# New offsets for the low and high halves of a decoder step's moving rows in SBUF

### What does this kernel compute?

```python
def _layer(x, conv_buf, pool_buf, pos, ...):          # cut
    h = x + 0.5 * _swiglu(_rmsnorm(x, norm_ffn1), w1g, w1u, w1d)     # D_FF = 5632
    u = _rmsnorm(h, norm_mix)
    b_gate, c_gate, v, z_pool, g_conv, g_pool = jnp.split(u @ w_in, SPLITS, axis=-1)
    conv_y, conv_state = _short_conv(c_gate * v, conv_buf, conv_w)
    y_conv = (b_gate * conv_y) @ w_conv_out
    pooled, pool_state = _multiscale_pool(z_pool, pool_buf, pos)     # windows 2, 4, 8, 16
    y_pool = jnp.einsum('blgc,gcd->blgd', pooled, w_pool_group).reshape(b, L, D_MODEL) * pool_scale
    h = h + (jax.nn.sigmoid(g_conv) * y_conv + jax.nn.sigmoid(g_pool) * y_pool) @ w_o
    return h + 0.5 * _swiglu(_rmsnorm(h, norm_ffn2), w2g, w2u, w2d), conv_state, pool_state
```

### What was edited?

High rows of both kinds lose their shift. Low rows are placed 64, 32, 128 and 192 bytes past the high rows' offset (projection rows, by chunk) and 64, 64, 32 and 32 bytes (product rows). The weight slots get a stride and shifts of their own, but the stride is the chunk and all shifts are 0, so weights stay where they were. Every reader and writer of a row takes its place from the same helper. Shifts are in words of 4 bytes.

```diff
--- before.py
+++ after.py
@@ -35,8 +35,8 @@
 SAMP = SEQS * STEPS
 T = META + SEQ + SAMP
 ROW = 384
-X_SHIFT = (0, 16, 32, 48)
-HID_SHIFT = (0, 0, 16, 16)
+XH_SHIFT, XL_SHIFT = (0, 0, 0, 0), (16, 8, 32, 48)
+HH_SHIFT, HL_SHIFT = (0, 0, 0, 0), (16, 16, 8, 8)
 LIVE = SEQ + SAMP
 CONV_PAST = 2
 CV = CONV_PAST + LIVE
@@ -47,6 +47,8 @@
 CHUNK = 1024
 RAW = 4
 SLOTS = 4
+SLOT = CHUNK
+WH_SHIFT, WL_SHIFT = (0, 0, 0, 0), (0, 0, 0, 0)
 PROJ = 4
 SPREAD = 8
 
@@ -172,8 +174,8 @@
         hid_hi = sb("hid_hi", [P, 4 * ROW + 64], F32R)
         hid_lo = sb("hid_lo", [P, 4 * ROW + 64], F32R)
         raw = sb("raw", [P, RAW, CHUNK])
-        w_hi = sb("w_hi", [P, SLOTS, CHUNK], F32R)
-        w_lo = sb("w_lo", [P, SLOTS, CHUNK], F32R)
+        w_hi = sb("w_hi", [P, SLOTS * SLOT], F32R)
+        w_lo = sb("w_lo", [P, SLOTS * SLOT], F32R)
         acc = sb("acc", [P, 2, KD, LIVE])
         ta = sb("ta", [P, 4, T])
         tb = sb("tb", [P, 4, T])
@@ -192,14 +194,31 @@
         ones = sb("ones", [P, P])
         bank = [ctx.enter_context(nc.psum_tensor(f"bank{b}", [P, 512], F32)) for b in range(8)]
 
-        def x_row(x, k, first):
-
-            at = k * ROW + X_SHIFT[k // 4]
-            return x[:, at + first:at + T]
-
-        def hid_row(x, t, width):
-            at = t * ROW + HID_SHIFT[t]
-            return x[:, at:at + width]
+        def x_hi(k, first):
+
+            at = k * ROW + XH_SHIFT[k // 4]
+            return xn_hi[:, at + first:at + T]
+
+        def x_lo(k, first):
+            at = k * ROW + XL_SHIFT[k // 4]
+            return xn_lo[:, at + first:at + T]
+
+        def g_hi(t, width):
+            at = t * ROW + HH_SHIFT[t]
+            return hid_hi[:, at:at + width]
+
+        def g_lo(t, width):
+            at = t * ROW + HL_SHIFT[t]
+            return hid_lo[:, at:at + width]
+
+        def slot_hi(slot, first=0, last=CHUNK):
+
+            at = slot * SLOT + WH_SHIFT[slot]
+            return w_hi[:, at + first:at + last]
+
+        def slot_lo(slot, first=0, last=CHUNK):
+            at = slot * SLOT + WL_SHIFT[slot]
+            return w_lo[:, at + first:at + last]
 
         yconv, ypool = acc[:, 0], acc[:, 1]
         acc_flat = acc[:].rearrange("p a k t -> p (a k t)")
@@ -384,10 +403,10 @@
             hid, spr, p = Tally(hid_lo_done), Tally(spread_done, KD), Tally(p_done)
             LOW, HIGH = (0, 1, 2, 3), (4, 5, 6, 7)
 
-            def three_passes(out, slot, cols, x_hi, x_lo, start, stop):
-                pe.matmul(out, w_hi[:, slot, cols], x_hi, start=start, stop=False)
-                pe.matmul(out, w_hi[:, slot, cols], x_lo, start=False, stop=False)
-                return pe.matmul(out, w_lo[:, slot, cols], x_hi, start=False, stop=stop)
+            def three_passes(out, slot, col, hi, lo, start, stop):
+                pe.matmul(out, slot_hi(slot, col, col + P), hi, start=start, stop=False)
+                pe.matmul(out, slot_hi(slot, col, col + P), lo, start=False, stop=False)
+                return pe.matmul(out, slot_lo(slot, col, col + P), hi, start=False, stop=stop)
 
             def project(n, banks, first_token, norm=None, between=None):
 
@@ -404,8 +423,8 @@
                         for t, b in enumerate(banks):
                             col = kk * 256 + t * P
                             last = three_passes(bank[b][:, 0:T - first_token], (n + c) % SLOTS,
-                                                slice(col, col + P), x_row(xn_hi, k, first_token),
-                                                x_row(xn_lo, k, first_token), k == 0, k == KD - 1)
+                                                col, x_hi(k, first_token), x_lo(k, first_token),
+                                                k == 0, k == KD - 1)
                     last.then_inc(used, 1)
 
             def spread(n, banks, width, tiles, first, last, ready):
@@ -419,8 +438,7 @@
                 for m, b in enumerate(banks):
                     for kk, k in enumerate(tiles):
                         col = kk * 512 + m * P
-                        ins = three_passes(bank[b][:, 0:width], n % SLOTS, slice(col, col + P),
-                                           hid_row(hid_hi, k, width), hid_row(hid_lo, k, width),
+                        ins = three_passes(bank[b][:, 0:width], n % SLOTS, col, g_hi(k, width), g_lo(k, width),
                                            first and kk == 0, last and kk == 1)
                     if last and m < 3:
                         ins.then_inc(bank_full, 1)
@@ -649,7 +667,7 @@
 
                 act.wait_ge(loaded[n % RAW], ch.loaded(n))
                 act.wait_ge(used, ch.count(n + 1))
-                act.activation(w_hi[:, n % SLOTS, :], raw[:, n % RAW, :], ACT.Copy).then_inc(hi_done, 1)
+                act.activation(slot_hi(n % SLOTS), raw[:, n % RAW, :], ACT.Copy).then_inc(hi_done, 1)
 
             def chunk_used(n):
 
@@ -683,7 +701,7 @@
                     act.wait_ge(hid_done, hid.at(1))
                     hid.up()
                     x = ta[:, t, 0:width] if src is None else src[:, t % 2, 0:width]
-                    act.activation(hid_row(hid_hi, t, width), x, ACT.Copy).then_inc(hid_hi_done, 1)
+                    act.activation(g_hi(t, width), x, ACT.Copy).then_inc(hid_hi_done, 1)
 
             def square(norm, k):
                 if k >= 4:
@@ -694,7 +712,7 @@
 
             def hi_of_tile(norm, gain, k):
 
-                act.activation(x_row(xn_hi, k, first_of(norm)), h[:, k, first_of(norm):T], ACT.Copy,
+                act.activation(x_hi(k, first_of(norm)), h[:, k, first_of(norm):T], ACT.Copy,
                                scale=vecs[:, gain + k:gain + k + 1]).then_inc(xt_hi, 1)
 
             def square_tiles(norm, spread_before, q):
@@ -904,8 +922,8 @@
                     return
 
                 dve.wait_ge(hi_done, ch.count(n + 1))
-                dve.tensor_tensor(w_lo[:, n % SLOTS, :], raw[:, n % RAW, :],
-                                  w_hi[:, n % SLOTS, :].bitcast(F32), ALU.subtract).then_inc(lo_done, 1)
+                dve.tensor_tensor(slot_lo(n % SLOTS), raw[:, n % RAW, :],
+                                  slot_hi(n % SLOTS).bitcast(F32), ALU.subtract).then_inc(lo_done, 1)
 
             def chunk_used(n):
 
@@ -950,16 +968,16 @@
                     dve.wait_ge(hid_hi_done, hh.at(1))
                     hh.up()
                     x = ta[:, t, 0:width] if src is None else src[:, t % 2, 0:width]
-                    dve.tensor_tensor(hid_row(hid_lo, t, width), x, hid_row(hid_hi, t, width).bitcast(F32),
+                    dve.tensor_tensor(g_lo(t, width), x, g_hi(t, width).bitcast(F32),
                                       ALU.subtract).then_inc(hid_lo_done, 1)
 
             def lo_of_tile(norm, gain, k):
 
 
                 dve.wait_ge(xt_hi, KD * norm + k + 1)
-                dve.scalar_tensor_tensor(out=x_row(xn_lo, k, first_of(norm)), in0=h[:, k, first_of(norm):T],
+                dve.scalar_tensor_tensor(out=x_lo(k, first_of(norm)), in0=h[:, k, first_of(norm):T],
                                          scalar=vecs[:, gain + k:gain + k + 1],
-                                         in1=x_row(xn_hi, k, first_of(norm)).bitcast(F32),
+                                         in1=x_hi(k, first_of(norm)).bitcast(F32),
                                          op0=ALU.mult, op1=ALU.subtract).then_inc(xn_done, 1)
 
             def add_square(norm, k):
```

### What does the profiler show before the change?

One profiled execution on the slowest core, in us unless ns is written; L12 is line 12 of the kernel. 1 busy time (PEld: TensorE's weight loads), 2 busy tenths in 40 slices (PEclk: granted clock), 3 DMA queues, 4 the chain that ended last, 5 costly groups with the idle time before them and its releaser, 6 DMA issues.

```text
span 2810.1 us, 47809 instructions
## 1 busy us (share of the span) xinstructions
PE 2795.5 (99%) x18725; PEld 2792.4 (99%) x18725; DVE 1540.5 (55%) x2166; ACT 1051.7 (37%) x1283; POOL 12.3 (0%) x22
## 2 busy tenths in 40 slices
PE   9999999999999999999999999999999999999998
PEld 8999999999999999999999999999999999999998
DVE  6555455554555585555555555575555555555555
ACT  5333333333333353333333334363333333333334
POOL 0000000000000000000000000000000000000000
PEclk9999999999999999999999999999999999999999
DMA  6444444444444445444444444454444444444443
GB/s 195 150 143 142 135 148 142 142 142 142 142 142 142 134 136 157 150 143 141 157 141 157 150 149 142 149 157 150 150 149 149 149 149 149 149 149 149 149 149 105
DMA packets 347877, 412.27 MB, mean 147 GB/s; under 512 B 13040, under 2 KB 283504, under 8 KB 347447
## 3 DMA queue, kind: packets, MB, share of 16 engines
q1 hardware_dynamic: 347264, 410.24, 46.4%
q0 software_dynamic: 560, 1.32, 0.2%
HBM read 408.42 MB, written 3.32 MB: 147 GB/s over the span
## 4 chain that ended last, share of the span: by engine, by line
PE 98%; ACT 1%; DVE 0%; issue 0%; DMA 0%; SPq 0%; ACTq 0%; DVEq 0%
PE bank L388 33%; PE bank L390 33%; PE bank L389 33%; DMA acc<-in_x_sample 0%; ACT tb L692 0%; ACT w_hi L652 0%; PE bank L636 0%; SPq L293 0%; DVE tok L979 0%; DVE w_lo L907 0%; DVE xn_lo L960 0%; ACT h L711 0%; DVE h L1076 0%; PE bank L610 0%; ACT acc L733 0%
## 5 line engine op out<-in xcount | busy, mean ns | idle before, releaser
L907 DVE TENSOR_TENSOR w_lo<-raw,w_hi 128x1024 fp32r<-128x1024 f32 x772 | 943.9, 1226 | 1043.3 <-ACT w_hi L652 1042.2
L652 ACT ACTIVATE w_hi<-raw 128x1024 fp32r<-128x1024 f32 x772 | 814.5, 1057 | 1351.5 <-PE bank L390 1350.8
L388 PE MATMUL bank<-xn_hi,w_hi 128*128 128x320 f32 (+2 forms) x4224 | 1317.1, 312 | 2.9 <-DVE xn_lo L960 2.9
L390 PE MATMUL bank<-xn_hi,w_lo 128*128 128x320 f32 (+2 forms) x4224 | 1315.9, 312 | 0.0
L389 PE MATMUL bank<-xn_lo,w_hi 128*128 128x320 f32 (+2 forms) x4224 | 1315.0, 311 | 0.0
L388 PEld LDWEIGHTS bank<-xn_hi,w_hi 128*128 128x128 f32 x4224 | 792.9, 188 | 3.3 <-issue 3.3
L389 PEld LDWEIGHTS bank<-xn_lo,w_hi 128*128 128x128 f32 x4224 | 794.9, 188 | 0.0
L390 PEld LDWEIGHTS bank<-xn_hi,w_lo 128*128 128x128 f32 x4224 | 793.0, 188 | 0.0
L388 PE MATMUL bank<-hid_hi,w_hi 128*128 128x320 f32 (+1 forms) x1952 | 607.4, 311 | 0.3 <-issue 0.3
L390 PE MATMUL bank<-hid_hi,w_lo 128*128 128x320 f32 (+1 forms) x1952 | 607.2, 311 | 0.0
L389 PE MATMUL bank<-hid_lo,w_hi 128*128 128x320 f32 (+1 forms) x1952 | 605.5, 310 | 0.0
(11 more groups left out here) (109 smaller groups left out, 493.6 us busy)
## 6 DMA issues: line engine op xcount, KB each, us to landing
raw<-in_w_ffn_gate SPq DMA_DIRECT2D x176, 512.0 KB, 3.5
raw<-in_w_ffn_up SPq DMA_DIRECT2D x176, 512.0 KB, 3.5
raw<-in_w_ffn_down SPq DMA_DIRECT2D x176, 512.0 KB, 3.6
raw<-in_w_in SPq DMA_DIRECT2D x176, 512.0 KB, 3.5
raw<-in_w_conv_out SPq DMA_DIRECT2D x32, 512.0 KB, 3.9
raw<-in_w_o SPq DMA_DIRECT2D x32, 512.0 KB, 3.7
raw<-in_w_pool_group SPq DMA_DIRECT2D x4, 512.0 KB, 4.3
out<-acc SPq DMA_DIRECT2D x8, 256.0 KB, 3.0
```

Of the source, the lines that this page charges most:

```text
L388: pe.matmul(out, w_hi[:, slot, cols], x_hi, start=start, stop=False)
L390: return pe.matmul(out, w_lo[:, slot, cols], x_hi, start=False, stop=stop)
L652: act.activation(w_hi[:, n % SLOTS, :], raw[:, n % RAW, :], ACT.Copy).then_inc(hi_done, 1)
L907: dve.tensor_tensor(w_lo[:, n % SLOTS, :], raw[:, n % RAW, :], w_hi[:, n % SLOTS, :].bitcast(F32), ALU.subtract).then_inc(lo_done, 1)
```

### How fast was the old version?

| | before |
|---|---|
| median of 3 runs | 2812.11 us |
| profiled execution, its own time | 2811.87 us |
| its span | 2810.1 us |
| TensorE busy | 2795.5 us (99%), 18725 matmuls |
| VectorE, ScalarE busy | 1540.5 us (55%), 1051.7 us (37%) |
| mean DMA rate | 147 GB/s |
| granted TensorE clock | 0.999 |

### What was predicted before the run?

TensorE's chain of waits was taken to bound the kernel; 2812 us minus 3 at best, or plus 3 if FFN1's excess doubles, gave likeliest 2811 us, range 2790 to 2822.

### Did it help?

The kernel needs nearly the same time, 0.47% less.

The changed kernel takes 2799.11 us (median of 4 runs, 2798.72 to 2800.05) against 2812.14 us (4 runs) for the kernel before in the same comparison: ratio 0.9953, 95% interval 0.9942 to 0.9965, 13.0 us or 0.47% faster. The profiled execution took 2799.0 us with a span of 2797.2 us, 12.9 us under the span before; the granted clock is 0.999 in both.

What follows compares the result with a forecast made beforehand.

Steps and rivals of the forecast that it cites:

- What bounds the kernel: Whole kernel: TensorE has 98% of the span, a third per pass; only a matmul's start to start time matters.
- the 13 ns beside the columns: All stages: beside its columns (133.3 ns for 320) a matmul pays some 13 ns, the same in every stage.
- FFN1's excess: FFN1: some phase or writer costs 2.5 ns on some matmuls; removing all, 0.4 ns on about 6,700 matmuls, wins 3 us.
- The convolution as proof that odd offsets are free: Convolution: rows begin 56 bytes past a row yet cost only their columns, so a 32 byte offset should cost nothing.
- The way named for faster: All three passes: like phases of consecutive passes clash; 1 ns off 18,500 matmuls gives 2793 us; faster had chance 0.31.

### Why the prediction held its range and missed the way

The forecast was 2811 us, no change likeliest, in a range of 2790 to 2822; measured were 2799.1 us, 13.0 us faster. The range held by its width: the sum behind the 2811 us had at most 3 us to win.

Below, a triple is the three passes of one weight tile on one row, from start to start. A row's place is how many bytes its first read column lies past k x 1536 in its buffer. The weight tiles' place is 0, save in the last run told here: they start at multiples of 512 bytes in their buffers, and the row and weight buffers of this kernel are each a multiple of 256 bytes long.

**What bounds the kernel.** The prediction said that TensorE's three passes are the whole path and that only the distance of their starts can move the time. Right: no instruction, byte or wait changed, TensorE has 98% of the chain before and after, and the 13.0 us are 13.3 us of shorter distances between matmul starts.

**The step that failed: the 13 ns beside the columns taken as fixed.** A matmul of 320 columns takes 133.3 ns of columns at the granted clock of 1.00 (2.4 GHz) and took 146.6 ns. The prediction found some 13 ns in every stage and saw no excess to win outside FFN1. It is no constant. The main cause of the gain is where the low row starts, against the high row and against the weights: with the high row of the products at the weights' place and the low row 64 or 32 bytes past it, the three passes of a 320 column tile took 433.4 ns in an FFN2 turn; with both rows at shift 0 they took 440.0 ns. On the product rows this is 7.1 us of the 13.0. Taking away the old shifts alone won 5.0 us, and the low rows' new places the other 8.0. With the new places given to the product rows alone the kernel took 2805.39 us; with all rows at shift 0 it took 2807.15 us and the products were back at 440.0 ns.

**FFN1's excess, right in kind and mis-sized.** The prediction gave it at most 3 us, with 153.3 ns a matmul (460 ns a triple) as the floor. It was right that the excess sat in some phase: chunks 2 and 3, whose rows stood 128 and 192 bytes in, took 462.3 and 467.8 ns a triple. With all shifts at 0 they took 460.5 and 460.0 ns, 3.7 us by the starts. But 460 ns was no floor either: with the low row at 128 bytes and the high one at 0 the triple takes 453.9 ns. These two chunks won 6.4 us together.

**The convolution as proof that odd offsets are free: the proof fails.** The prediction read 146.8 ns a matmul from a stretch that mixes 322 and 320 columns, and took that as the columns' own price although the rows start 56 bytes in. By chunk the same stage had triples of 440.4 to 448.7 ns for one and the same 322 columns. The mean hid this. In the changed kernel chunks 0 and 1 went from 440.7 and 440.4 to 446.4 and 447.0 ns, and the stage's 322 column tiles took 0.7 us longer in all. With all shifts at 0, and so both halves of a row 56 bytes in, all four chunks took 440.0 ns. So a start at 56 bytes cost nothing by itself; it cost when the old shifts put both halves at 184 or 248 bytes (445.9 and 448.7 ns), or when the halves stood at 56 and 120 or 56 and 88 bytes (446.4 and 447.0 ns).

**The way named for faster, half right.** It was that like phases of consecutive passes clash, 1 ns off all 18,500 matmuls, 2793 us. In the products at 320 columns, 3744 of these matmuls, like phases do cost 6.6 ns a triple, 2.2 ns a matmul. Unlike phases alone win nothing: the projection rows at 320 columns got distances of 64, 32, 128 and 192 bytes, and stay at 439.2 to 439.9 ns, 2176 triples without a gain. Their high rows start at token 16, 64 bytes past the weights' place. Moving the product rows 64 (rows 0 and 1) and 128 bytes (rows 2 and 3) on with the distance of low from high kept cost 10 us (2809.32 us). Moving the projection rows so that, from token 16 on, the high one starts at 256 bytes and the low one 64 or 32 bytes past it brought them to 433.4 to 433.8 ns, 13.2 us, of which FFN1 gave back 7.8 (2793.47 us). And moving the weights 64 bytes, with the product rows, brought chunks 0 and 1 of the unmoved projection rows to 433.7 and 433.3 ns (2793.39 us). So what counts is the start of each row against the weights. A clash with the writes of ScalarE and VectorE is not it: the 413 of these projection triples that ran while both engines were idle took 440.0 ns with all shifts at 0 and 433.3 ns with the high rows at 256 bytes.

The Trainium skill, "TensorE: Matmul & The Clock Gate", section "Step-by-step: what each phase is for", says that the moving operand and the weight load have separate read ports of SBUF and that loading the next tile's weights takes no read bandwidth from the running matmul. Read as a rule for placing tiles, it would have the last of these kernels run as if the weights had not moved; chunks 0 and 1 changed by 5.5 and 6.5 ns a triple, so for the placing of tiles the measurement decides. That bandwidth is what the two share is not shown by it.

**What stays open.** The runs show that the places decide and against what they count, not which part of the memory or of TensorE does it, nor whether the high or the low weights decide (both were moved together), nor why, with the high row at the weights' place, 320 columns gain most from a low row at 64 or 32 bytes and 336 columns only from one at 128. That 256 bytes is a full turn is shown only so far as the move to 256 bytes acted like 0, and as high rows 64 bytes ahead of the weights took the 466.5 ns of high rows 192 bytes past them (FFN1's chunk 1).

### What carries over to other kernels?

Where TensorE is the whole path and every matmul streams alike, compare the start to start time by tile, column count and phase of the address, not by stage: a mean over a stage hid 440 beside 449 ns here. Count the place of the first column that is really read (a slice from token 16 moves it 64 bytes), against the weights, and choose it for each column count by itself. Over this whole kernel a change of offsets alone was worth 0.5% to 0.7% (2799.11 and 2793.39 us).

### What did the runs show of the hardware?

- The time of three float32r passes on one tile often settles at steps. Where one triple after the other took the same time, it was 433.3, 440.0, 446.7, 453.3, 460.0 or 466.7 ns, multiples of 6.67 ns. At the granted clock of 2.4 GHz that is the time of 16 columns, 64 bytes of a float32 row. Other groups, such as product rows at 128 and 160 bytes (443.4 ns), swing between several values. The same 320 columns cost 11.1 or 13.3 ns a matmul beside the 133.3 of the columns.
- The split within a triple shifts with the place too: at 320 columns product rows 0 and 1 went from 146.6, 146.6 and 146.6 ns for the three passes to 141.0, 147.5 and 145.9 ns; the gain is between the start of high with high and that of the pass behind it.
- The Trainium skill, "TensorE: Matmul & The Clock Gate", section "Wait — 56ns, not 53.3ns?", has back to back matmuls at their columns plus a fixed 2.5 ns or so. Here the part beside the columns was 11 to 16 ns (433.3 ns a triple at 320 columns, 467.8 ns at 336) and not fixed; the page measured bf16, which no run here has.
